# Gate and up products of a 1024-token FFN in Strassen's seven-product form, with the hidden activations spilled to DRAM

**Profiler page.** One profiled execution on the slowest core, in us unless ns is written; L12 is line 12 of the kernel. 1 busy time (PEld: TensorE's weight loads), 2 busy tenths in 40 slices (PEclk: granted clock), 3 DMA queues, 4 the chain that ended last, 5 costly groups with the idle time before them and its releaser, 6 DMA issues.

```text
span 1267.8 us, 16153 instructions; the slowest of 8 cores (1261.0 to 1267.8 us)
## 1 busy us (share of the span) xinstructions
PE 1234.0 (97%) x7038; PEld 1084.6 (86%) x7038; DVE 501.8 (40%) x637; ACT 288.4 (23%) x430; POOL 131.1 (10%) x98
## 2 busy tenths in 40 slices
PE   4999999999999999999999999999998999999998
PEld 3788888888888888888888889998987999999997
DVE  6753232333232233332323665336538722222063
ACT  3222111111111121111111440143225432200113
POOL 4100000000000000000000335004113051000100
PEclk9999999999999999999999999999999999999999
DMA  7121122111112111122110241155313493887872
GB/s 230 34 83 38 39 58 67 50 50 28 48 42 67 51 44 32 42 67 67 44 32 23 69 150 34 39 161 149 72 51 118 156 343 99 275 269 259 269 248 85
DMA packets 38719, 129.31 MB, mean 102 GB/s; under 512 B 4712, under 2 KB 5608, under 8 KB 38520
## 3 DMA queue, kind: packets, MB, share of 16 engines
q1 hardware_dynamic: 35568, 121.55, 30.7%
q10 hardware_dynamic: 3080, 6.72, 2.0%
HBM read 124.14 MB, written 0.52 MB: 98 GB/s over the span
## 4 chain that ended last, share of the span: by engine, by line
PE 94%; DVE 3%; DMA 1%; ACT 0%; issue 0%; SPq 0%; POOL 0%; DVEq 0%; POOLq 0%; ACTq 0%
PE ps L443 21%; PE ps L445 21%; PE ps L444 21%; PE ps L488 17%; PE ps L497 3%; PE ps L499 3%; PE ps L498 3%; DVE r L1154 1%; PE ps L693 1%; DMA xt<-in_x 1%; DVE r L1150 1%; PE ps L642 1%; PE ps L575 1%; DMA raw<-in_w_dk 1%; PE ps L740 1%; PE ps L615 0%
## 5 line engine op out<-in xcount | busy, mean ns | idle before, releaser
L443 PE MATMUL ps<-r,w_hi 128*128 128x512 f32 x800 | 313.8, 392 | 20.2 <-DVE r L1154 19.6
L444 PE MATMUL ps<-r,w_hi 128*128 128x512 f32 x800 | 312.8, 391 | 0.0
L445 PE MATMUL ps<-r,w_lo 128*128 128x512 f32 x800 | 312.6, 391 | 0.0
L443 PEld LDWEIGHTS ps<-r,w_hi 128*128 128x128 f32 x800 | 151.1, 189 | 54.3 <-DVE r L1154 22.1
L445 PEld LDWEIGHTS ps<-r,w_lo 128*128 128x128 f32 x800 | 151.1, 189 | 31.6
L444 PEld LDWEIGHTS ps<-r,w_hi 128*128 128x128 f32 x800 | 151.2, 189 | 31.2
L848 ACT ACTIVATE w_hi<-raw 128x1024 fp32r<-128x1024 f32 (+2 forms) x99 | 95.2, 964 | 200.5 <-PE ps L445 160.4
L443 PE MATMUL ps<-hd,w_hi 128*128 128x512 f32 x352 | 136.9, 389 | 0.0
L444 PE MATMUL ps<-hd,w_hi 128*128 128x512 f32 x352 | 136.9, 389 | 0.0
L445 PE MATMUL ps<-hd,w_lo 128*128 128x512 f32 x352 | 136.9, 389 | 0.0
L1114 DVE TENSOR_TENSOR w_lo<-raw,w_hi 128x1024 fp32r<-128x1024 f32 (+2 forms) x90 | 111.0, 1234 | 60.3 <-ACT w_hi L848 60.1
(11 more groups left out here) (245 smaller groups left out, 1594.2 us busy)
## 6 DMA issues: line engine op xcount, KB each, us to landing
raw<-in_w_gate SPq DMA_DIRECT2D x28, 512.0 KB, 3.6
raw<-in_w_up SPq DMA_DIRECT2D x25, 512.0 KB, 3.6
raw<-in_w_down SPq DMA_DIRECT2D x18, 384.0 KB, 3.2
raw<-in_w_down SPq DMA_DIRECT2D x16, 320.0 KB, 2.9
raw_more<-in_w_up SPq DMA_DIRECT2D x10, 512.0 KB, 4.6
raw_late<-in_w_gate SPq DMA_DIRECT2D x9, 512.0 KB, 4.6
raw_late<-in_w_up SPq DMA_DIRECT2D x9, 512.0 KB, 4.8
xt<-in_x SPq DMA_DIRECT2D x8, 512.0 KB, 12.9
```

The source lines that it names most:

```text
L443: pe.matmul(dst, w[0], x_hi, start=first, stop=False, skip_group_check=True)
L444: pe.matmul(dst, w[0], x_lo, start=False, stop=False, skip_group_check=True)
L445: return pe.matmul(dst, w[1], x_hi, start=False, stop=last, skip_group_check=True)
```

**Timings so far.**

| | before |
|---|---|
| timed runs | 1269.57 and 1444.36 us, median 1356.97 us |
| the profiled execution's time | 1269.54 us |
| its span, slowest core | 1267.8 us (cores 1261.0 to 1267.8) |
| granted clock, mean of each core | 0.995 to 0.997 |
| PE / PEld busy | 1234.0 us (97%) / 1084.6 us (86%) |
| DVE / ACT / POOL busy | 501.8 (40%) / 288.4 (23%) / 131.1 us (10%) |
| HBM read / written | 124.14 MB / 0.52 MB |

**Computes.**

```python
def swiglu(h, w_gate, w_up, w_down):
    return (jax.nn.silu(h @ w_gate) * (h @ w_up)) @ w_down

x = x + 0.5 * swiglu(rmsnorm(x, ffn1_norm[l]), ffn1_w_gate[l], ffn1_w_up[l], ffn1_w_down[l])   # (1024, 1024)
h = rmsnorm(x, mix_norm[l])
...   # mixers, cross attention, second FFN and a pooling block: unchanged
```

**Change tried.** The 22 gate and up pairs are written as one 2x2 block product. Its blocks are the halves of the contraction, the gate and up weights of one tile, and the two token halves of 512. Seven products of 4 contraction steps by 3 matmuls (84 matmuls of 512 columns) replace 96. Seven split token operands are made at the start and stay in SBUF (`op`, 16 KB each a partition). For each tile VectorE makes four weight sums and splits seven half-width weights with ScalarE. ScalarE copies four partial results out of PSUM (`keep`) and VectorE adds them to others in PSUM (`join`). The space of `hd` is then taken, so that each split hidden tile (1 MB) is stored to DRAM (`spill`), and all down products come afterwards, in chunks of 4, 6, 6 and 6 tiles that are loaded back. `x` is loaded once for the operands and again for the residual. The sums of squares for the first norm, before on GpSimd with four fp32r matmuls, are 16 float32 matmuls of 512 columns between the first products.

```diff
-CHUNKS = ((0, 6), (6, 6), (12, 5), (17, 5))
+CHUNKS = ((0, 4), (4, 6), (10, 6), (16, 6))
...
+PRODUCTS = ((A11, B11, 0, True), (S1A, T1B, 2, True), (S2A, T2B, 0, False), (S4A, B22, 2, False), (A12, B21, 1, True), (S3A, T3B, 0, False),
+            (A22, T4B, 3, True))
...
+        hds = (hd_even, hd, hd_even, hd)
...
+            def store_hidden(f):
+                sp.wait_ge(sem["hidden_lo"], f + 1)
+                sp.dma_start(spill[f], hid[:].bitcast(F32)).then_inc(sem["hidden_stored"], 16)
+
+            def load_hidden(c, t):
+                f = CHUNKS[c][0] + t
+                sp.wait_ge(sem["hidden_stored"], 16 * (f + 1))
+                sp.dma_start(hds[c][:, t].bitcast(F32), spill[f]).then_inc(hidden_use(c, t)[0], 16)
+
+            for f in range(FT):
+                if f + 2 < FT:
+                    sp.wait_ge(sem["up_lo"], 3 * (f + 1))
+                    load_up("w_gate1", f + 2, gate_in)
+                    load_up("w_up1", f + 2, up_in)
+                if f:
+                    store_hidden(f - 1)
+
+            last = NP * (FT - 1)
+            sp.wait_ge(sem["product_done"], last)
+            for u in range(3):
+                load(u)
+            for t in range(4):
+                sp.wait_ge(sem["product_done"], last + 1 + t // 2)
+                load_hidden(0, t)
+            for m in range(KT):
+                sp.wait_ge(sem["product_done"], last + 3 + m // KH)
+                sp.dma_start(xt[:, m].rearrange("p (h n) -> p h n", h=2), a["x"][m // KH, :, :, m % KH].rearrange("h p n -> p h n")).then_inc(x_in[m], 16)
+            for u in range(3, 6):
+                load(u)
+            store_hidden(FT - 1)
+            sp.wait_ge(sem["product_done"], NP * FT)
+            for t in range(CHUNKS[1][1]):
+                load_hidden(1, t)
+            for u in range(6, len(UNITS)):
+                for c in (2, 3):
+                    if u == KT * c - 1:
+                        sp.wait_ge(sem["group_done"], DONE[f"f1_down{c - 2}"][-1])
+                        for t in range(CHUNKS[c][1]):
+                            load_hidden(c, t)
                 load(u)
...
+            def product(f, i):
+
+                weight, operand, bank_, first = PRODUCTS[i]
+                hi_part = 1 if operand == T4B else 0
+                dst, w = ps[:, 4 * (f % 2) + bank_], wa[f % 2]
+                for k in range(KH):
+                    if f == 0:
+                        pe.wait_ge(sem["block_lo"], KH * i + k + 1)
+                    mm = three(dst, (w[:, 0, weight, k], w[:, 1, weight, k]), op[operand][:, hi_part, k], op[operand][:, 1 - hi_part, k],
+                               first and k == 0, k == KH - 1)
+                mm.then_inc(sem["product_done"], 1)
...
+                for k in range(2):
+                    mm = pe.matmul(ps[:, 4 + cols], ones_r[:].bitcast(F32), square_buf[:, j % 3, k], start=j in (0, 2) and k == 0,
+                                   stop=j in (5, 7) and k == 1, skip_group_check=True)
...
-            wide_pair(N["f1_up0"], U["f1_up0"], 0)
-            stat_parts(N["stat1"], 1)
-            pairs = 0
+            for f in range(FT):
+                before = 4 * (f - 2)
+                pe.wait_ge(sem["up_lo"], 3 * f + 1)
+                if f == 1:
+                    pe.wait_ge(sem["first_mean"], 1)
+                if f >= 2:
+                    pe.wait_ge(sem["product_kept"], before + 4)
+                product(f, 0)
...
+                pe.wait_ge(sem["up_lo"], 3 * f + 2)
+                if f >= 2:
+                    pe.wait_ge(sem["joined"], before + 1)
+                product(f, 1)
...
+                pe.wait_ge(sem["product_kept"], 4 * f + 1)
+                product(f, 2)
...
+                pe.wait_ge(sem["product_kept"], 4 * f + 2)
+                product(f, 3)
...
+                product(f, 4)
...
+                pe.wait_ge(sem["product_kept"], 4 * f + 3)
+                product(f, 5)
+
+                pe.wait_ge(sem["up_lo"], 3 * f + 3)
+                if f >= 2:
+                    pe.wait_ge(sem["joined"], before + 4)
+                product(f, 6)
+
+            pe.wait_ge(sem["constants_in"], 16)
             for c, (t0, k) in enumerate(CHUNKS):
-                for j in range(2 if c == 0 else 0, 2 * k):
-                    wide(N[f"f1_up{c}"] + j, U[f"f1_up{c}"] + j, r0)
                 for m in range(KT):
-                    wide(N[f"f1_down{c}"] + m, U[f"f1_down{c}"] + m, hd, range(k), (sem["hidden_lo"], pairs) if m == 0 else None)
-                pairs += k
+                    n, u = N[f"f1_down{c}"] + m, U[f"f1_down{c}"] + m
+                    if n < 4:
+                        pe.wait_ge(sem["joined"], 4 * (FT - 1) if n < 2 else 4 * FT)
+                    free(n)
+                    wait_split(pe, u)
+                    for t in range(k):
+                        if m == 0:
+                            pe.wait_ge(*hidden_use(c, t))
+                        mm = wide_step(n, u, t, hds[c], t, t == 0, t == k - 1)
+                    mm.then_inc(sem["group_done"], 1)
...
+            for f in range(1, FT):                      # ScalarE
+                more = f + 1 < FT
+                if more:
+                    gate_hi(f + 1)
+                keep(f, 0)
+                hidden_hi(f - 1)
+                keep(f, 1)
+                if more:
+                    sums_hi(f + 1, 0)
+                keep(f, 2)
+                if more:
+                    sums_hi(f + 1, 1)
+                    corner_hi(f + 1)
...
+                for i in range(2):
+                    gate_silu(f, i)
+                keep(f, 3)
...
+            sum_lo(T2B, t2)                             # VectorE, from here on; the first tile's operands
+            for k in range(KH):
+                block_lo(B22, k, x22, gain1(KH + k))
...
+            sum_lo(T4B, t4)
+            sums()
+            dve.tensor_scalar(rstd[:], ps[:, 4:6].rearrange("p b n -> p (b n)"), 1.0 / D, EPS, ALU.mult, ALU.add).then_inc(sem["first_mean"], 1)
+            up_sums(1)
+            sums_lo(1)
+            corner_lo(1)
+            for i in range(4):
+                join(0, i)
+            inverse(rstd[:], rstd[:])
...
+            for f in range(1, FT):
+                hidden(f - 1)
+                if f + 1 < FT:
+                    up_sums(f + 1)
+                    gate_lo(f + 1)
+                    hidden_lo(f - 1)
+                    sums_lo(f + 1)
+                    corner_lo(f + 1)
...
+                join(f, 0)
+                scale_gate(f, 0)
+                join(f, 1)
+                scale_gate(f, 1)
+                join(f, 2)
+                join(f, 3)
```

More of the change, by code:

```diff
@@ L183, with build @@
 DIRECT = ("w_rq", "w_dq", "w_rg", "w_out", "w_q", "w_o", "w_gate2", "w_up2", "w_down2", "w_pool_u", "w_pool_gate", "w_group", "w_pool_out")
-def build(nc, a, out):
+def build(nc, a, out, spill):
     UNITS, U = weight_units()
@@ L241, in build @@
         gain2, ygain = here("gain2", [P, KT]), here("ygain", [P, H])
+        a_xq = base[0]
         xq = here("xq", [P, KT, Q])
@@ L253, in build @@
         assert base[0] <= nc.sbuf_usable_end, (base[0], nc.sbuf_usable_end)
+        op, opf = ([over(f"{name}{i}", [P, 2, KH, 512], dt, a_xt + 16 * i * K1) for i in range(NP)] for name, dt in (("op", F32R), ("opf", F32)))
+        x11, x12, x22, x21 = opf[T4B][:, 0], opf[T4B][:, 1], opf[B22][:, 1], opf[B21][:, 1]
+        t1, t3, t2, t4 = opf[T1B][:, 1], opf[T3B][:, 1], opf[T4B][:, 1], opf[T4B][:, 0]
+        wa, waf = ([over(f"{name}{i}", [P, 2, NP, KH, P], dt, a_xt + at * K1) for i, at in enumerate((140, 112))]
+                   for name, dt in (("wa", F32R), ("waf", F32)))
+        raw_up = over("raw_up", [P, 2, 2, KT, P], F32, a_xt + 168 * K1)
+        square_buf = over("square_buf", [P, 3, 2, 512], F32, a_t)
+        hid = over("hid", [P, 2, S], F32R, a_t)
+        gate_hidden = over("gate_hidden", [P, S], F32, a_xq)
+        up_value = acc
+        kept = over("kept", [P, 4, 512], F32, a_xq + 4 * K1)
+        assert a_xq + 12 * K1 <= base[0] - 64 * 4 - P * 4
+        hd_even = over("hd_even", [P, 6, 2, S], F32R, a_r0)
+        hds = (hd_even, hd, hd_even, hd)
         ones, ident = cst[:, C_ONES:C_ONES + P], cst[:, C_ID:C_ID + P]
@@ L346, in build @@
         x_in = [semaphore(f"x_in{k}") for k in range(KT)]
+        gate_in, up_in = ([semaphore(f"{name}_in{i}") for i in range(2)] for name in ("gate", "up"))
+        hidden_in = [[semaphore(f"hidden_in{i}_{t}") for t in range(6)] for i in range(2)]
         def raw_of(u):
@@ L391, in memory_tile, with hidden_use @@
             return (T1, T2)[qt]
+        def hidden_use(c, t):
+            return hidden_in[c % 2][t], 16 * (1 + (c >= 2 and t < CHUNKS[c - 2][1]))
         block = ctx.enter_context(nc.Block())
@@ L418, in load, with load_up @@
                 sp.dma_start(raw_of(u)[:, 0:k], src).then_inc(raw_in[raw_slot(u)], 16)
[L420 to L424, removed]
```

(209 more changed lines are left out.)

138 lines of the change are left out of this document (79 added, 59 removed).

**Outcome.** Run time went down by 0.71%.

| | before | after |
|---|---|---|
| median time | 1269.51 us (ten executions) | 1260.07 us (eleven executions, 1258.44 to 1263.78) |
| ratio to before, 95% interval | | 0.9929 [0.9917, 0.9942] |
| profiled execution, span of the slowest core | 1267.8 us | 1258.2 us |
| mean granted clock by core | 0.995 to 0.997 | 0.981 to 0.984 |
| TensorE / VectorE / ScalarE busy | 1234.0 / 501.8 / 288.4 us | 1194.2 / 647.9 / 394.1 us |

The median of 1356.97 us first given for the kernel before came from two executions, of which one, at 1444 us, was disturbed.

A forecast was written before the change was run, and what follows sets the result against it. TensorE was taken to bound the whole first FFN, so a matmul removed is time removed: 1269.5 - 60 (matmuls) + 16 (start) + 8 (turn) = 1234 us, with no steady-state loss. Range 1218 to 1256 us.

The forecast's parts named there:

- TensorE bounds this FFN: First FFN: TensorE busy throughout, so removing 12 of 96 matmuls from each of 22 tiles saves 60 us.
- No loss in the steady state: Each tile takes TensorE 19.0 us, VectorE about 14.5, ScalarE about 8; copies and additions have slack, so no loss.
- The risk named: Every tile: late or slowed VectorE operations make it last 23 us, total 1322 us; chance of slower by over 2% 0.08.
- The turn to the down products: After the 22 tiles: large transfers at 270 GB/s come late at the start and the seventh down unit, 8 us.
- The start: First tiles: operands and sums on VectorE leave tile 0 36 us behind, before about 25; with the reciprocal, 16 us.
- the reciprocal: On VectorE, 6.6 us between the weight splits of the second and third tile, costing another 4 us.
- VectorE work of 36 us: First tile: about 30 operations of 512 columns at some 0.65 us, plus about 14 us of 1024-column work.

**Why the prediction missed.**

The forecast was 1234 us (1218 to 1256), faster by over 2% with 0.73. Measured: 1260.1 us, 0.7% faster. The direction held, the size did not. The main cause is order and not work: with only the order of six loads and of ScalarE's first instructions changed, the same kernel takes 1239.8 us, 20.3 of the 26 us that were missing.

- **TensorE bounds this FFN, and 12 of 96 matmuls a tile go, worth 60 us. Right.** 264 matmuls at 0.2267 us are 59.8 us, and 200 to 440 us of the changed kernel show 1061 matmuls in 240 us without a stop.
- **No loss in the steady state. Right.** VectorE went from 29% to 74% busy there, and from 80 to 440 us TensorE never waited. The risk named, 4 us lost in every tile, did not occur.
- **The turn to the down products costs 8 us. Wrong, and the larger miss: 24.7 us.** The forecast saw TensorE late at the first and at the seventh down unit, but not at the fourth, and it summed bytes over rate for the large transfers only. What stopped TensorE for 7.7 us (fourth unit) and 6.0 us (seventh) were weights of 256 KB. The first of them stood behind 4 MB of `x`: SyncE, which issues the DMAs, took 20 us to issue the eight pieces, and the weight, issued at 481.8 us, landed 17.8 us later. Those of the seventh to ninth unit stood behind 6 MB of hidden tiles, and their buffers came free only when the late ones were split; the first was issued at 501.1 us and landed 22.9 us later. The DMA engines moved 288 to 301 GB/s from 480 to 520 us. Behind the two stops came matmuls at half the clock, 3.4 us in all, which the forecast priced at nothing. With those six loads moved forward, the same bytes and nothing else changed, the kernel took 1246.7 us, 13.4 less. The Trainium skill, "DMA: Bandwidth & Descriptors", in the section on queues, rings and completion order, says that on each DMA engine descriptors are consumed in ring order; by that rule a small load is not taken up before what stands ahead of it. The trace agrees: the last piece of `x`, issued at 480.3 us, landed at 499.1 us, and the first weight behind it at 499.6.
- **The start costs 16 us, of which the reciprocal 4. Wrong: 24.1 us.** The first tile was forecast to end near 55 us and ended at 58 (its last two products start at 52.7 us). The forecast did not price the 16 float32 matmuls of the squares, 14.4 us of TensorE in that tile; made in fp32r, on the cores that kept the full clock, they let the 22 tiles end 2.0 us sooner. (Its terms add up to 15 and not 16 us, and its VectorE work of 36 us is 33.5 by the durations that it names; both are small beside the miss.) The reciprocal was put "between the splits" on VectorE, as a delay of the weights. It acted on another path: ScalarE's next instructions were the first tile's Silus, which need the reciprocal's result, and behind them stood the copy out of PSUM that the third product of the second tile waits for. The 6.6 us on VectorE became a stop of 9.0 us and, behind it, 21 matmuls from 72.85 to 80 us, 7.15 us for 4.8 us of work, so 2.4 us lost to a granted clock of 0.50: 11.4 us where 4 were forecast. With three copies, and the weight split that precedes them, ahead of the two Silus and nothing else changed, the kernel took 1253.1 us, 6.9 less; 2.8 us of waiting came back one tile later.
- **Both causes are shown together.** With the six loads and the copies both moved the kernel took 1239.8 us, the sum of the two gains, 5.8 us above the forecast. So 20.3 of the 26 us that were missing are order alone. In that kernel's trace the start costs 16.3 us and the turn 10.6, near the 16 and 8 forecast; for the start this is in part luck, as its terms were not those forecast (2.8 us of waiting in the third tile, and the unpriced sums).

The stop at the start is read like this. VectorE in the changed kernel:

```profile
62.83 6.55 DVE L1388 RECIPROCAL rstd<-rstd 128x1024 f32<-128x1024 f32 x1
69.41 1.29 DVE L1457 TENSOR_TENSOR gate_hidden<-gate_hidden,rstd 128x512 f32<-128x512 f32 x2
```

ScalarE, with the two Silus, a weight split and then the copy:

```profile
70.13 1.23 ACT L1047 ACTIVATE gate_hidden<-gate_hidden 128x512 f32<-128x512 f32 x2 [7.87 <-DVE gate_hidden L1457]
...
71.27 1.04 ACT L1014 ACTIVATE wa<-raw_up 128x1024 fp32r<-128x1024 f32 x1
...
72.22 0.58 ACT L1036 ACTIVATE kept<-ps 128x512 f32<-128x512 f32 x1
```

And TensorE, which had stopped at 63.8 us:

```profile
72.85 0.80 PE L528 MATMUL ps<-op,wa 128*128 128x512 f32 x1 [9.02 <-ACT kept L1036]
```

The copy carries no idle time of its own, since ScalarE was busy just before it; the idle time stands two instructions earlier, at the Silus. That is the mark of a head-of-line wait: TensorE's releaser is not the culprit, the first instruction with idle time ahead of it on the releaser's engine is. The moved copies, which took the stop away, confirm the reading. The turn, on the queue's own engine (start, time spent issuing) and on ScalarE:

```profile
461.62 20.15 SPq L499 DMA_DIRECT2D xt<-in_x  x8
481.81 6.76 SPq L450 DMA_DIRECT2D raw<-in_w_down  x3
...
490.62 5.94 SPq L480 DMA_DIRECT2D hd<-hidden_spill  x6
501.10 39.59 SPq L450 DMA_DIRECT2D raw<-in_w_down  x9
```

```profile
499.65 1.92 ACT L1006 ACTIVATE w_hi<-raw 128x512 fp32r<-128x512 f32 x3 [22.53 <-DMA raw<-in_w_down]
524.07 1.23 ACT L1006 ACTIVATE w_hi<-raw 128x512 fp32r<-128x512 f32 x2 [22.50 <-DMA raw<-in_w_down]
```

ScalarE waited 22.5 us twice for a weight. TensorE's wait list puts both stops down to VectorE's split, which was the last step only.

What stays open: of the 24.7 us of the turn, some 11 are left with the order changed, the four waits for the first hidden tiles among them; whether fewer bytes would remove them was not tried. Nor was it separated how much of the weights' lateness is the time that SyncE spends issuing and how much is the queue. Of the 5.8 us between the forecast and the kernel with both orders changed, some 2 are the float32 sums by the traces; the rest is not accounted for.

**What to carry to other kernels.**

When a change moves a stage's operands into the same queue as its weights, cost the small loads by what stands ahead of them, not by their own size: here a 256 KB load issued behind 6 MB, in a queue moving 300 GB/s, landed 23 us after its issue. Where an in-order engine serves both a slow chain (a norm's reciprocal, then an activation) and a copy that TensorE waits for, put the copy first, and look at every stage's first and last turn, where the order that is right for the steady state has a different last input. And add to stops like these what the lower clock takes behind them: here 2.4 us behind a stop of 9.0, and 3.4 us behind two of 7.7 and 6.0.

**What the runs showed of the hardware.**

With both orders changed and the first norm's sums of squares in fp32r, two neighbouring cores had, in all four executions, a low mean clock; in the profiled one it was for a time neither full nor half. Core 7 in the profiled execution:

```profile
60.00:100.00 40.00, 38.78 (x147) 31.57 (x146) 34.83 (x38) 17.37 (x23) 0.00 (x0) 0.81 0.31 109
100.00:200.00 100.00, 100.00 (x396) 83.01 (x395) 67.78 (x77) 37.69 (x52) 0.00 (x0) 0.85 0.26 96
200.00:260.00 60.00, 60.00 (x267) 49.67 (x266) 43.40 (x51) 26.04 (x36) 0.00 (x0) 1.00 0.33 122
```

Core 4 of the same execution:

```profile
100.00:200.00 100.00, 100.00 (x443) 82.81 (x442) 75.09 (x87) 42.65 (x59) 0.00 (x0) 1.00 0.31 106
```

From 100 to 200 us core 7 makes 396 matmuls where core 4, at 1.00, makes 443: 47 x 0.2267 = 10.7 us lost in that window, most of the 12 us between their spans. The Trainium skill, "TensorE: Matmul & The Clock Gate", in the part on the clock gate, tells of a peak-current limit that takes a whole die to 13/16 of the clock once three of its cores run dense matmuls, and holds it while the load lasts. The level agrees (0.81), but the rest does not, and the measurement decides: here it holds for two cores of a die, ends by itself before 200 us under the same load, and the other two cores of that die are at 1.00 from 100 to 200 us. In the changed kernel all eight cores make 1501 or 1502 matmuls from 100 to 440 us at a granted clock of 1.00. What starts the lower level, and why the kernel with the float32 sums shows nothing of the kind, the runs do not tell.

A float32 matmul of 512 columns stands in the trace as two records, 0.45 us each: 32 records take 14.4 us for 16 matmuls, so 0.90 us for one, where an fp32r matmul takes 0.227 us.
